# Slot numbers by arithmetic, one tile loop per engine, and a hoisted first gather in a mixture-of-experts kernel

### Which function is being tuned?

```python
x = x + mix                                  # output projection and residual
hf = _rmsnorm(x, g_norm_ffn)
lg = (hf @ w_rg) + b_rg; gsel = top_k(lg, 1)             # group
le_g = (hf @ w_re + b_re) restricted to that group
tv, ti = lax.top_k(le_g, 2)                              # two experts
w = softmax(tv) * softmax(lg)[gsel]
for e in range(32):
    h = silu(hf @ w_g[e]) * (hf @ w_u[e])
    y = y + gates[:, e:e + 1] * (h @ w_d[e])
out = _rmsnorm(x + y, g_final)
```

### Which lines change?

The place of each token in every expert (`place_e`) becomes one slot number for each of a token's two choices, counted over all tiles; GpSimd lowers both by 64 for each tile and works out from them which choice, if any, falls into the coming tile (five dependent steps instead of two). With that, GpSimd, ScalarE and VectorE run one loop over all tiles; TensorE and SyncE keep their loops over experts. The first selection is made from the places before the tile counts are known, and the first gather is issued ahead of the loop, without the wait for the counts. The row numbers of the results stay in `y_all`, one column for each tile, in place of a chain of four buffers. In the router, the logits of a token tile are multiplied one step earlier, and `route(2, 3)` stands before the last residual addition. The places for a selection are made a tile earlier than before. The loads of up and down of expert 2 stand where they stood.

```diff
@@ -176,7 +176,8 @@
         le_g, top_g, top_e = [route_f[:, 800 + 40 * n:840 + 40 * n].rearrange("p (i e) -> p i e", i=NT)
                               for n in range(3)]
         one_g = route_f[:, 920:940].rearrange("p (i e) -> p i e", i=NT)
-        place_e = rstd_row[:, 0:320].rearrange("p (e c i) -> p e c i", e=NE, c=2)
+        slot_b = rstd_row[:, 0:320].rearrange("p (k i e) -> p k i e", k=2, i=NT)
+        slot_a = rstd_row[:, 320:480].rearrange("p (i e) -> p i e", i=NT)
         tiles_before = rstd_row[:, 340:532].rearrange("p (i e) -> p i e", e=NE)
         logit = rstd_row[:, 160:340].rearrange("p (i n) -> p i n", i=NT)
         pad8 = sb("pad8", [P, NT, 8])
...
@@ -187,14 +188,12 @@
         tok_id = sb("tok_id", [P, NT, 4], BF16)
         tok_4 = sb("tok_4", [P, NT])
         half_y = sb("half_y", [P, 1])
-        y_new = sb("y_new", [P, 1], U32)
-        y_next = sb("y_next", [P, 1], U32)
-        y_mid = sb("y_mid", [P, 1], U32)
+        y_all = sb("y_all", [P, TILES_MAX + 4], U32)
         y_now = sb("y_now", [P, 1], U32)
         half_of = sb("half_of", [P, 1])
         row_u = sb("row_u", [P, 1], U32)
-        tile_tt = sb("tile_tt", [P, 2, NT])
-        zero_nt = sb("zero_nt", [P, 2, NT])
+        step_of = sb("step_of", [P, 2, NT])
+        next_of = sb("next_of", [P, 2, NT])
         rt = sb("rt", [P, 12, NT])
         eg = rt[:, 8:12, :].rearrange("p g i -> p i g")
         ntile = sb("ntile", [P, NE])
...
@@ -546,58 +542,47 @@
 
             put_rows()
             pool.wait_ge(s["hf_kept"], 16 * NT)
+            pool.wait_ge(s["idx_ready"], 1)
+            gather()
             pool.wait_ge(s["pos_done"], 1)
-            pool.sem_inc(s["base_step"], 1)
-            with pool.Fori(0, NE) as e:
-                first, end = tiles_of(pool, e)
-                pool.wait_ge(s["base_step"], e + first + 1)
-                pool.tensor_copy(place_b, place_e[:, bass.ds(e, 1)].rearrange("p e c i -> p (e c) i"))\
-                    .then_inc(s["base_step"], 1)
-                with pool.Fori(first, end) as w:
-                    pool.wait_ge(s["base_step"], e + w + 2)
-                    pool.wait_ge(s["sel_ready"], w + 1)
-                    pool.tensor_tensor(place_c, place_b, zero_nt[:], ALU.add).then_inc(s["place_ready"], 1)
-                    pool.wait_ge(s["place_ready"], w + 1)
-                    pool.tensor_tensor(place_b, place_b, tile_tt[:], ALU.subtract).then_inc(s["base_step"], 1)
-                    pool.wait_ge(s["idx_ready"], w + 1)
-                    pool.wait_ge(s["xt_ready"], w + 1)
-                    gather()
-                    pool.wait_ge(s["y_kept"], 16 * w + 16)
-                    pool.sem_inc(s["row_asked"], 1)
-                    pool.tensor_copy(y_now[:], y_next[:]).then_inc(s["y_moved"], 1)
-                    pool.wait_ge(s["y_moved"], 2 * w + 1)
-                    pool.sem_inc(s["row_asked"], 1)
-                    pool.tensor_copy(y_next[:], y_mid[:]).then_inc(s["y_moved"], 1)
-                    pool.wait_ge(s["y_moved"], 2 * w + 2)
-                    pool.sem_inc(s["row_asked"], 1)
-                    pool.tensor_copy(y_mid[:], y_new[:]).then_inc(s["y_shift"], 1)
-                    pool.wait_ge(s["y_copied"], w + 2)
-                    pool.wait_ge(s["y_shift"], w + 1)
-                    put_rows()
-
-            pool.sem_inc(s["place_ready"], 2)
             tiles = pool.value_load(first_i[0:1, NE:NE + 1], min_val=1, max_val=TILES_MAX)
-            pool.wait_ge(s["idx_ready"], tiles + 1)
-            pool.wait_ge(s["xt_ready"], tiles + 1)
-            gather()
-            pool.sem_inc(s["y_shift"], 1)
+            with pool.Fori(0, tiles) as w:
+                pool.wait_ge(s["sel_ready"], w + 3)
+                pool.sem_inc(s["row_asked"], 1)
+                pool.tensor_scalar(slot_of, slot_of, -float(TT), None, ALU.add).then_inc(s["slot_step"], 1)
+                pool.wait_ge(s["slot_step"], 5 * w + 1)
+                pool.sem_inc(s["row_asked"], 1)
+                pool.tensor_scalar(step_of[:, 0], slot_of[:, 1], 0.0, None, ALU.is_ge)
+                pool.tensor_scalar(step_of[:, 1], slot_of[:, 1], float(TT), None, ALU.is_lt).then_inc(s["slot_step"], 1)
+                pool.wait_ge(s["slot_step"], 5 * w + 2)
+                pool.sem_inc(s["row_asked"], 1)
+                pool.tensor_tensor(place_c[:, 1], step_of[:, 0], step_of[:, 1], ALU.mult)
+                pool.tensor_tensor(next_of[:, 0], slot_of[:, 1], slot_of[:, 0], ALU.subtract).then_inc(s["slot_step"], 1)
+                pool.wait_ge(s["slot_step"], 5 * w + 3)
+                pool.sem_inc(s["row_asked"], 1)
+                pool.tensor_tensor(next_of[:, 1], next_of[:, 0], place_c[:, 1], ALU.mult).then_inc(s["slot_step"], 1)
+                pool.wait_ge(s["slot_step"], 5 * w + 4)
+                pool.sem_inc(s["row_asked"], 1)
+                pool.tensor_tensor(place_c[:, 0], next_of[:, 1], slot_of[:, 0], ALU.add).then_inc(s["slot_step"], 1)
+                pool.wait_ge(s["slot_step"], 5 * w + 5)
+                pool.sem_inc(s["place_ready"], 1)
+                pool.wait_ge(s["idx_ready"], w + 2)
+                pool.wait_ge(s["xt_ready"], w + 2)
+                gather()
+                pool.wait_ge(s["y_kept"], 16 * w + 16)
+                pool.sem_inc(s["row_asked"], 1)
+                pool.tensor_copy(y_now[:], y_all[:, bass.ds(w, 1)]).then_inc(s["y_moved"], 1)
+                pool.wait_ge(s["y_moved"], w + 1)
+                pool.wait_ge(s["y_copied"], w + 3)
+                put_rows()
+
             pool.wait_ge(s["y_kept"], 16 * tiles + 16)
             pool.sem_inc(s["row_asked"], 1)
-            pool.tensor_copy(y_now[:], y_next[:]).then_inc(s["y_moved"], 1)
-            pool.wait_ge(s["y_moved"], 2 * tiles + 1)
-            pool.sem_inc(s["row_asked"], 1)
-            pool.tensor_copy(y_next[:], y_mid[:]).then_inc(s["y_moved"], 1)
-            pool.wait_ge(s["y_moved"], 2 * tiles + 2)
-            pool.sem_inc(s["row_asked"], 1)
-            pool.wait_ge(s["y_copied"], tiles + 2)
+            pool.tensor_copy(y_now[:], y_all[:, bass.ds(tiles, 1)]).then_inc(s["y_moved"], 1)
+            pool.wait_ge(s["y_moved"], tiles + 1)
+            pool.wait_ge(s["y_copied"], tiles + 3)
             put_rows()
             pool.wait_ge(s["y_kept"], 16 * tiles + 32)
-            pool.sem_inc(s["row_asked"], 1)
-            pool.tensor_copy(y_now[:], y_next[:]).then_inc(s["y_moved"], 1)
-            pool.wait_ge(s["y_moved"], 2 * tiles + 3)
-            pool.wait_ge(s["y_copied"], tiles + 3)
-            put_rows()
-            pool.wait_ge(s["y_kept"], 16 * tiles + 48)
             pool.sem_inc(s["rows_done"], 1)
 
 
@@ -941,8 +926,8 @@
                 if i == 0:
                     pe.wait_ge(s["weighed"], GB)
                 out_project(t, 0)
-                if i >= 2:
-                    router(i - 2)
+                if i >= 1:
+                    router_turn(i - 1)
                 out_project(t, 1)
                 if t == 4:
 
@@ -953,9 +938,8 @@
                                         ones[:, 0:1], start=True, stop=True)
                     ins.then_inc(s["ssq_ps"], 1)
                 if i >= 1:
-                    router_turn(i - 1)
+                    router(i - 1)
             router_turn(NT - 1)
-            router(NT - 2)
             router(NT - 1)
 
 
@@ -984,13 +968,13 @@
                     ins = pe.transpose(xtp[:, P * c:P * c + P], xrow[:, c:512:4], ident[:])
                 ins.then_inc(s["xt_ready"], 1)
 
-            for t in range(2):
-                pe.wait_ge(s["sel_ready"], 2 + t)
-                if t == 1:
-                    pe.wait_ge(s["idx_ready"], 1)
-                number()
+            pe.wait_ge(s["sel_ready"], 2)
+            number()
             pe.wait_ge(s["row_in"], 16)
             turn()
+            pe.wait_ge(s["sel_ready"], 3)
+            pe.wait_ge(s["idx_ready"], 1)
+            number()
             pe.wait_ge(s["pos_done"], 1)
 
             def expert(n, e, rounds):
@@ -1233,21 +1217,20 @@
...
-            with act.Fori(0, NE) as e:
-                first, end = tiles_of(act, e)
-                with act.Fori(first, end) as w:
...
-                    act.wait_ge(s["y_kept"], 16 * w + 48)
-                    act.copy(y_out, yp).then_inc(s["y_copied"], 1)
+            tiles = act.value_load(first_i[0:1, NE:NE + 1], min_val=1, max_val=TILES_MAX)
+            with act.Fori(0, tiles) as w:
...
+                act.wait_ge(s["y_kept"], 16 * w + 32)
+                act.copy(y_out, yp).then_inc(s["y_copied"], 1)
...
@@ -1689,13 +1672,13 @@
             group_norm(1, stat[:, 1, NT - 1:NT], pp[3][:, 1, NT - 1:NT])
             for t in range(4, 2 * NT):
                 i, m = t % NT, t // NT
+                if t == 2 * NT - 1:
+                    route(2, 3)
                 op_out(t)
                 if t == 4:
                     group_norm(2, stat[:, 2, :], pp[3][:, 1, NT:2 * NT])
```

(104 more changed lines are left out.)

### What does the profiler show before the change?

One profiled execution on the slowest core, in us unless ns is written; L12 is line 12 of the kernel. 1 busy time (PEld: TensorE's weight loads), 2 busy tenths in 40 slices (PEclk: granted clock), 3 DMA queues, 4 the chain that ended last, 5 costly groups with the idle time before them and its releaser, 6 DMA issues.

```text
span 842.9 us, 15189 instructions
## 1 busy us (share of the span) xinstructions
PE 746.2 (89%) x5062; PEld 476.5 (57%) x5063; DVE 320.7 (38%) x777; ACT 213.1 (25%) x448; POOL 166.8 (20%) x380
## 2 busy tenths in 40 slices
PE   4999974889999981999999979779999999999964
PEld 2555553647654551666666646456666666666631
DVE  4888769591225364222222212112122212222216
ACT  3201244311532230122222222122222222222213
POOL 2024000310003002322232221221222232223210
PEclk9999998799989995899999999989999999999997
DMA  8403063066737888599999999999999988999927
GB/s 307 151 0 116 32 71 64 2 101 209 239 150 301 330 284 344 230 425 428 424 429 427 424 427 429 428 426 430 425 427 428 428 350 364 429 426 426 394 105 287
DMA packets 47465, 255.38 MB, mean 303 GB/s; under 512 B 19626, under 2 KB 24618, under 8 KB 34096
## 3 DMA queue, kind: packets, MB, share of 16 engines
q1 hardware_dynamic: 40432, 242.86, 73.0%
q0 software_dynamic: 6240, 11.46, 3.6%
q10 hardware_dynamic: 768, 0.72, 0.2%
HBM read 241.38 MB, written 22.30 MB: 313 GB/s over the span
## 4 chain that ended last, share of the span: by engine, by line
PE 75%; DVE 9%; DMA 9%; ACT 3%; issue 2%; another core or an unknown queue 1%; POOLq 0%; SPq 0%; POOL 0%; DVEq 0%; ACTq 0%
PE pair L1009 24%; PE pair L1031 14%; PE pair L769 8%; PE pair L620 7%; DMA band<-in_w_exp_up 6%; PE pair L1010 5%; PE pair L984 2%; PE pair L621 2%; PE pair L1022 2%; PE pair L908 1%; PE pair L665 1%; DMA band<-in_x_t 1%; PE pair L684 1%; ACT ext L1244 1%
## 5 line engine op out<-in xcount | busy, mean ns | idle before, releaser
L1009 PE MATMUL pair<-slot,probs 128*64 128x256 f32 x576 | 134.1, 393 | 10.3 <-DMA slot<-in_w_exp_up 9.0
L1009 PE MATMUL pair<-band,probs 128*64 128x256 f32 x608 | 135.7, 382 | 4.8 <-DMA ext<-in_w_exp_up 3.7
L1010 PE MATMUL pair<-slot,probs 128*64 128x256 f32 x576 | 134.2, 394 | 0.0
L1712 DVE TENSOR_TENSOR ext<-iota_t,ext 128x640 bf16<-128x640 f32 x38 | 32.0, 841 | 261.2 <-POOL ext L559 255.1
L1009 PEld LDWEIGHTS pair<-slot,probs 128*64 128x64 f32 x576 | 81.4, 142 | 48.5 <-issue 25.5
L1009 PEld LDWEIGHTS pair<-band,probs 128*64 128x64 f32 x608 | 83.7, 138 | 40.9 <-issue 16.2
L620 PE MATMUL pair<-band,slot 128*128 128x512 f32 x160 | 84.3, 609 | 13.4 <-DMA slot<-in_w_in_qkv 10.5
L536 POOL DMA_INDIRECT probs<-hf_scr,row_u x38 | 40.1, 1056 | 214.2 <-DVE row_u L1724 188.1
L1010 PEld LDWEIGHTS pair<-slot,probs 128*64 128x64 f32 x576 | 81.6, 143 | 0.0
L1010 PE MATMUL pair<-band,probs 128*64 128x256 f32 x352 | 77.8, 380 | 0.0
L769 PE MATMUL pair<-slot,band 128*128 128x512 f32 x160 | 74.2, 605 | 0.9 <-DVE band L1556 0.9
(11 more groups left out here) (370 smaller groups left out, 1037.5 us busy)
## 6 DMA issues: line engine op xcount, KB each, us to landing
slot<-in_w_exp_up SPq DMA_DIRECT2D x16, 2048.0 KB, 29.0
slot<-in_w_exp_down SPq DMA_DIRECT2D x16, 2048.0 KB, 29.8
slot<-in_w_exp_gate SPq DMA_DIRECT2D x16, 2048.0 KB, 24.3
band<-in_w_exp_gate SPq DMA_DIRECT2D x16, 2048.0 KB, 26.7
ext<-in_w_exp_down SPq DMA_DIRECT2D x8, 2048.0 KB, 34.0
ext<-in_w_exp_up SPq DMA_DIRECT2D x8, 2048.0 KB, 33.1
band<-in_w_exp_up SPq DMA_DIRECT2D x8, 2048.0 KB, 29.4
band<-in_w_exp_down SPq DMA_DIRECT2D x8, 2048.0 KB, 30.0
```

The source lines that it names most:

```text
L1009: pe.matmul(gu[j][0:TT], lhs, gate_w[e_n][:, h, c, out], start=n == 0, stop=n == KD - 1)
L1010: ins = pe.matmul(gu[j][TT:P], lhs, up_w[e_n][:, h, c, out], start=n == 0, stop=n == KD - 1)
L1712: tt(sel, iota_t[:].unsqueeze(1).to_broadcast([P, NT, P]), place_of[:, 0].unsqueeze(2).to_broadcast([P, NT, P]), ALU.is_equal)
```

### How fast was the old version?

| what | value |
|---|---|
| time, median of 3 runs | 845.28 us (843.36 to 847.12) |
| the profiled execution: time, span | 845.05 us, 842.9 us |
| TensorE busy | 746.2 us, 89% of the span |
| VectorE, ScalarE, GpSimd busy | 38%, 25%, 20% |
| chain of waits by engine | PE 75%, DVE 9%, DMA 9%, ACT 3% |
| moved from and to HBM | 241.38 MB read, 22.30 MB written, 313 GB/s over the span |

### What was predicted before the run?

The change was taken to move only the chain of waits from the last output projection to the first expert tile; 0.5, 1.3 and 0.9 us sum to 2.7 us won, forecast 842.4 us, range 838.8 to 845.3.

### Did it help?

New time over old: 1.0034, so close to no change.

The changed kernel takes 847.78 us (median of 20 runs, 845.89 to 851.94) against 844.62 us for the kernel before on the same chips: ratio 1.0034, 95% interval 1.0021 to 1.0048. It is slower by about 3 us; 842.4 us had been forecast. The profiled execution took 847.9 us, its span is 845.8 us.

What follows compares the result with a forecast made beforehand.

Steps and rivals of the forecast that it cites:

- the first term: Before the last residual addition: routing of token tile 2 (309.48 to 313.11) leaves the path, 0.5 us won of 3.6.
- The selection and the hoisted gather: Before tile 0: first selection no longer waits for tile counts, 1.3 us; gather issued without register reads and slot copies, 0.9.
- The gather's own part: From row numbers written to first gather issued: 1.7 us before, perhaps 0.8 once hoisted, so 0.9 us won.
- GpSimd's five steps for a tile: In the tile loop: five chained steps replace two but run a tile ahead; nothing there is TensorE's to wait for.
- The late start of tile 0 carried through: From tile 0 on: the start's 2.7 us gain carries through, as the weight stream moves with tile 0 and TensorE is busy.
- The risk that was named: First gather: issued sooner, it queues behind more of expert 2's three loads, flight another 7.62 us, 850.2 us; slower 0.07.

### Why was the prediction wrong?

The forecast was 842.4 us, from three terms: 0.5 us from routing one token tile earlier, 1.3 us from a first selection that no longer waits for the tile counts, and 0.9 us from a gather issued ahead of GpSimd's loop. They add up to 2.7 us, which taken from 845.28 us gives 842.6; the last 0.2 us of the forecast stand in no term. The kernel became 3 us slower, 847.78 against 844.62 us, because the first term had the wrong sign: up to the start of the last routing part (`route(3, 5)`) the change lost 4.36 us.

**The step that failed** is that the routing of token tile 2 (`route(2, 3)` on VectorE) leaves the path when it is moved ahead of the last residual addition, with an estimate of 0.5 us won. It was true of the stretch behind the last residual addition and overlooked the stretch ahead of it. In the kernel before VectorE had no free time there: it ended the routing of the first two token tiles as TensorE ended the projection that the addition waits for. VectorE's last two instructions and TensorE's projection of the kernel before:

```profile
307.60 0.42 DVE L1684 TENSOR_TENSOR rstd_row<-rstd_row,ext 128x32 f32<-128x32 f32 x2
308.16 1.28 DVE L1556 SCALAR_TENSOR_TENSOR band<-pair,stat,band 128x1024 f32<-128x1024 f32 x1
```

```profile
304.37 3.68 PE L769 MATMUL pair<-slot,band 128*128 128x512 f32 x8
```

VectorE is through at 308.02 and the projection at 308.05 (ends of matmuls are modelled by the profile). Another 3.6 us of routing in front of the addition therefore delay it, from 9.61 to 12.65 us behind the addition of the token tile before: by 3.04 us, since VectorE came to them some 0.5 us sooner in the new order, and by 3.51 us (13.12) in the old one. Ahead of the addition the routing stood on the path almost in full. Behind it, it had been covering TensorE's transposes (1.12 us) and logits (3.67 us for two token tiles) and ScalarE's copy between them, which come behind the same addition; with the routing gone from there, these became the path. TensorE's rows of the kernel before:

```profile
310.13 1.12 PE L920 MATMUL pair<-ident,band 128*128 128x128 f32 x8 [1.19 <-ACT probs L1221]
311.08 3.67 PE L934 MATMUL pair<-ext,probs 128*128 128x36 f32 x32
```

**The main cause, shown by undoing and by doing alone.** The early routing part on VectorE delayed the last residual addition by 3.04 us, and the work behind it with it. With only this routing part put back behind the addition, the last routing part came 3.82 us sooner than in the changed kernel (16.92 instead of 20.74 us behind the addition of the token tile before), and the kernel took 843.56 us against 845.56 for the kernel before, 0.9971 instead of 1.0034. With VectorE's move alone in the kernel before, it took 847.63 us against 846.16, a ratio of 1.0034 (1.0008 to 1.0061); with the whole router part alone, 849.43 against 845.56, 1.0062. TensorE's new order is not the cause: with it kept and VectorE's undone, the last addition started at 9.61 us as before.

**The clock made it dearer.** Behind the delayed addition TensorE ran at 1.2 GHz (granted clock 0.50): transposes 1.97 us, logits 3.65 us for one token tile. In the kernel before, the same transposes and the logits of two token tiles ran at 1.00 (1.12 and 3.67 us). Three idle-filling matmuls of 512 columns, 2.82 us of work that nobody needs, kept the clock of the changed kernel at 1.00, brought the logits to 1.98 us and `route(3, 5)` 2.49 us forward; the time was then that of before (1.0005, 0.9980 to 1.0031), though this interval overlaps that of the change. So of the 4.36 us lost, about 1.9 are the order and 2.5 the clock, an estimate from one trace of each. The obvious reason, the 2.78 us in which TensorE waits for the addition, does not suffice: with a second round of the logits in it the wait shrank to 0.98 us, and the clock fell all the same, before 310.70 us, while TensorE was busy with that second round until 310.78; nothing was won (847.65 us). The Trainium skill ("TensorE: Matmul & The Clock Gate", section "What's actually happening") says that "the default state is throttled, and activity releases the throttle". The run with the dense matmuls agrees; the run with the repeated logits shows that a busy row in the trace was not enough here.

**What was right.** The selection and the hoisted gather were forecast to win 2.2 us and won 2.40: `route(3, 5)` to the gather's issue went from 12.38 us (28.76 - 16.38) to 9.98 (30.72 - 20.74). The gather's own part, forecast at 0.9, was 0.85 us: from its row numbers to its issue it took 0.89 us (327.82 to 328.71) instead of 1.74. GpSimd's five steps for a tile, instead of two, held nothing up: without the routing move the kernel is faster than before. The late start of tile 0 carried through: 3.16 us at its down projection, 3.41 at the last store (from 514.66 to 518.07 us behind the addition of token tile 3). That the two agree so closely is partly luck, since the stretch between them varies by over 4 us from one execution to another.

**The risk that was named** was the gather's flight, doubled by the loads beside it. It happened in small, 7.62 to 8.36 us, and not for the reason given: the gather was not issued sooner as the loads go, but 9.11 us behind the first of them (319.60 to 328.71) instead of 6.76 (320.55 to 327.31). Why it flew longer even so is not shown. The Trainium skill ("DMA: Bandwidth & Descriptors", section "Queues, rings and completion order") says that each DMA engine takes turns between its queues, a packet at a time. The traces agree in kind: in the kernel before, the gather landed at 334.93, while the third load, issued at 321.40 with 17.8 us to landing, was under way until 339.2; in the changed kernel the two landed 0.9 us apart, at 337.07 and 337.95. With two of the three loads held back, and the first one landed, the gather took 3.06 us from issue to use, and the kernel 841.04 us against 845.56. A gather in company is not stuck behind all of it, and it pays over 5 us here.

**Left open:** what in TensorE's work decided the clock at this place; only these two fillings were run. And the stretch from the first down projection to the last store takes 460.9 to 465.2 us in the eight traces, also where its code is the same. It goes with TensorE's clock: from 565 to 700 us the granted clock was 1.00 in the three traces with 460.9 to 462.1 us and 0.97 to 0.99 in the five with 464.0 to 465.2, and two executions of the kernel before on one chip took 842.41 us at a mean granted clock of 0.951 and 849.96 at 0.942. What sets the clock there is not shown.

### What carries over to other kernels?

Work taken off the path behind an event is not free ahead of it: read, on the same engine, when it is through with its own work and when the event's other input arrives; here these were 0.03 us apart in the kernel before, and 3.6 us of "early" work became 3 us of delay. Where a critical engine's work hides other engines' work, taking it away wins only down to the next of them, and that one should be priced at the clock it will have when it starts late. For a small gather that everything waits for, it can be worth holding back large loads that are not yet needed: here 5.3 us of flight for one wait.

### What did the runs show of the hardware that was not expected?

TensorE's clock fell while the engine was busy: in the run with the logits of token tile 3 multiplied twice, it went from 1.00 to 0.50 before the end of 3.69 us of logits (matmuls of 36 columns), and in the run with 2.82 us of 512-column matmuls behind a single round of logits it stayed at 1.00 there. The kernel before shows the same fall, at the end of its 3.67 us of logits (0.99 from 314.40 to 314.60 us, 0.50 from 314.60 to 314.80), when both token tiles are all but through.

An indirect gather of 128 rows took 3.06 us from issue to use with no large load under way, and 8.40 beside two loads of 2 MB.

GpSimd's issue of a gather took 1448 ns in the mean after the change and 1056 before, for the same instruction. It now often runs beside VectorE's selection, as these rows of the kernel after show, GpSimd's and VectorE's:

```profile
592.14 1.47 POOL L532 DMA_INDIRECT probs<-hf_scr,row_u  x1 [4.34 <-DVE row_u L1703]
```

```profile
591.74 0.82 DVE L1695 TENSOR_TENSOR ext<-iota_t,ext 128x640 bf16<-128x640 f32 x1
592.48 0.17 DVE L1697 SCALAR_TENSOR_TENSOR tok_id<-ext,tok 128x5 bf16<-128x5 f32 x1
```

That the one slows the other was not tested, and the issue is off the path.
